# First FFN by sevens: three gates' silus moved behind the rounding of the next weights' sums, low parts of the sums in halves

### Which function is being tuned?

```python
def swiglu(h, w_gate, w_up, w_down):
    return (jax.nn.silu(h @ w_gate) * (h @ w_up)) @ w_down
    ...
        h = rms_norm(x, pre_ffn_g[l])
        x = x + rms_norm(swiglu(h, w_ffn_gate[l], w_ffn_up[l], w_ffn_down[l]), post_ffn_g[l])
```

### Which lines change?

The silu of gates 3, 5 and 7 no longer follows the gate unit; it is issued in the up unit of the same pair, behind the rounding of the second half of the next unit's sums and ahead of the copy of product 5. In these three up units the copy of product 3 is issued behind the rounding of the sums' first half instead of ahead of it. In the six up units of the split pairs the low part of the next unit's sums is made by two instructions of 128x1024 instead of one of 128x2048; the first of them waits only for the rounding of the first half.

```diff
+LATE_SILU = [PARTS[n][1] for n in BY_SEVEN]
...
             def up_out(layer, p):
 
                 u, g, n = unit_of(layer, "up", p), group_of(layer, "up", p), product_index(layer, "up", p)
-                if u + 1 in SEVENS:
+                if layer == 0 and p in SPLIT_PAIRS:
+                    raw_lo(u + 1)
+                    sums_lo(u + 1, 0, 2)
+                    sums_lo(u + 1, 2, 4)
+                elif u + 1 in SEVENS:
                     raw_lo(u + 1)
                     sums_lo(u + 1)
                 else:
...
-            def seven(t, g, n, u, after=None):
+            def seven(t, g, n, u, after=None, late_silu=None):
...
-                product_out(quarter(t, 0, 0), g, 0, n, 3)
+                if late_silu is None:
+                    product_out(quarter(t, 0, 0), g, 0, n, 3)
                 if after is not None:
                     raw(u, 2)
                 if more:
                     sums_first(u)
+                if late_silu is not None:
+                    product_out(quarter(t, 0, 0), g, 0, n, 3)
+                if more:
                     sums_second(u)
+                if late_silu is not None:
+                    silu(0, late_silu)
                 product_out(quarter(t, 1, 1), g, 0, n, 5)
...
                 seven(gate, g, n, u + 1, after)
-                if u + 1 in SEVENS and SEVENS[u + 1][2] != "down" or layer:
+                if layer or p not in LATE_SILU and p - 1 not in LATE_SILU:
                     silu(layer, p)
...
-                seven(up, g, n, u + 1)
+                seven(up, g, n, u + 1, late_silu=p if layer == 0 and p in LATE_SILU else None)
```

### What did one profiled run look like?

The page is one execution under the profiler, slowest core; times in us unless marked ns, Lnnn a source line. Parts: engine busy times, 40 slices in busy tenths (PEclk is TensorE's granted clock), DMA queues, the critical chain, the costliest instruction groups (busy, mean ns, idle before and its releaser), DMA issues.

```text
span 1352.0 us, 20007 instructions
## 1 busy us (share of the span) xinstructions
PE 1330.4 (98%) x8520; PEld 1250.7 (93%) x8520; DVE 901.8 (67%) x1087; ACT 544.6 (40%) x801; POOL 405.6 (30%) x305
## 2 busy tenths in 40 slices
PE   8999999999999999999999999999999999999998
PEld 6999999999999999998988888999999898999997
DVE  6764687879888886566545656568786565655655
ACT  6223353454353534335444224335344252533434
POOL 1720331345545543114001110032133233324315
PEclk9999999999999999999999999999999999999999
DMA  8222232212223223243331422414222122132223
GB/s 305 71 72 63 63 141 67 89 63 94 77 79 94 66 92 94 70 160 128 108 123 63 158 79 92 149 54 156 79 63 94 63 94 94 63 94 84 76 97 134
DMA packets 89369, 132.04 MB, mean 98 GB/s; under 512 B 2416, under 2 KB 69744, under 8 KB 88512
## 3 DMA queue, kind: packets, MB, share of 16 engines
q1 hardware_dynamic: 83984, 108.04, 24.4%
q0 software_dynamic: 3616, 19.76, 4.0%
q10 hardware_dynamic: 1680, 2.96, 0.6%
HBM read 114.99 MB, written 15.76 MB: 97 GB/s over the span
## 4 chain that ended last, share of the span: by engine, by line
PE 84%; DVE 10%; ACT 4%; issue 2%; POOL 1%; ACTq 0%; DVEq 0%; POOLq 0%
PE ps L730 23%; PE ps L721 13%; PE ps L812 11%; PE ps L910 5%; PE ps L1016 5%; PE ps L1324 4%; PE ps L1029 4%; PE ps L767 4%; PE ps L850 2%; PE ps L1093 2%; DVE wl L1551 1%; PE ps L1037 1%; DVE up L1615 1%; PE ps L867 1%; ACT wh L2195 1%
## 5 line engine op out<-in xcount | busy, mean ns | idle before, releaser
L1386 DVE TENSOR_TENSOR wl<-stage,wh 128x2048 fp32r<-128x2048 f32 x46 | 112.4, 2443 | 58.7 <-ACT wh L2176 31.1
L2758 POOL TENSOR_TENSOR wsum_apart<-stage 128x512 f32<-128x512 f32 x26 | 34.9, 1341 | 350.0 <-DVE wl L1551 192.3
L1540 DVE TENSOR_TENSOR wbl<-stage,wbh 128x512 fp32r<-128x512 f32 x126 | 94.7, 784 | 37.8 <-ACT wbh L2185 37.1
L2167 ACT ACTIVATE wh<-stage 128x2048 fp32r<-128x2048 f32 x39 | 74.4, 1908 | 109.8 <-PE ps L721 69.1
L2185 ACT ACTIVATE wbh<-stage 128x512 fp32r<-128x512 f32 x126 | 73.7, 624 | 62.0 <-PE ps L1016 30.2
L1551 DVE TENSOR_TENSOR wl<-wsum_apart,wh 128x2048 fp32r<-128x2048 f32 (+1 forms) x27 | 60.7, 2252 | 33.0 <-ACT wh L2195 33.0
L2268 ACT ACTIVATE gate<-ps 128x320 f32<-128x320 f32 x72 | 31.3, 435 | 125.7 <-PE ps L730 88.9
L2681 POOL TENSOR_TENSOR small<-small 64x5 f32<-64x5 f32 (+1 forms) x10 | 12.2, 1221 | 198.0 <-DVE small L1401 197.9
L812 PE MATMUL ps<-xh,wh 128*128 128x320 f32 x224 | 70.5, 315 | 0.2 <-DVE wl L1386 0.2
L812 PE MATMUL ps<-xh,wl 128*128 128x320 f32 x224 | 69.2, 309 | 0.0
L812 PE MATMUL ps<-xl,wh 128*128 128x320 f32 x224 | 69.2, 309 | 0.0
(11 more groups left out here) (441 smaller groups left out, 4566.7 us busy)
## 6 DMA issues: line engine op xcount, KB each, us to landing
stage<-w_ffn_gate SPq DMA_DIRECT2D x22, 1024.0 KB, 5.4
stage<-w_ffn_up SPq DMA_DIRECT2D x22, 1024.0 KB, 5.3
stage<-w_ffn_down SPq DMA_DIRECT2D x22, 1024.0 KB, 5.1
stage<-w_in_odd SPq DMA_DIRECT2D x12, 1024.0 KB, 5.2
x_spill<-x POOLq DMA_DIRECT2D x3, 2560.0 KB, 10.6
x<-x_spill SPq DMA_DIRECT2D x3, 2560.0 KB, 10.4
stage<-w_in_even SPq DMA_DIRECT2D x4, 1024.0 KB, 5.7
stage<-w_out_even SPq DMA_DIRECT2D x4, 1024.0 KB, 5.0
```

The lines of the kernel that those rows point to most:

```text
L1386: dve.tensor_tensor(wl[:, s].rearrange("p k c -> p (k c)"), stage[:, s, :], f32(wh[:, s].rearrange("p k c -> p (k c)")), ALU.subtract).the ...
L1540: dve.tensor_tensor(of_blocks(vl, u), raw_blocks(u)[j], f32(of_blocks(vh, u)), ALU.subtract)
L2167: act.activation(wsh[:, u % 2, :], flat_stage(u), ACT.Copy).then_inc(w_hi, 1)
L2758: pool.tensor_tensor(s3, a11, a21, ALU.subtract).then_inc(s_sums, 1)
```

### What were the times without the change?

| what | value |
|---|---|
| median of 3 runs | 1353.88 us (1353.25 to 1354.4) |
| the profiled execution | 1353.85 us, its span 1352.0 us |
| TensorE busy over the span | 1330.4 us, 98% |
| VectorE, ScalarE, GpSimd busy | 67%, 40%, 30% |
| granted TensorE clock | 1.00 |
| from 310 to 400 us: TensorE, VectorE, ScalarE busy | 87.93, 77.67, 43.62 us |
| L1551, low part of a unit's four sums, 128x2048 in one piece, at 377.48 us | 2.29 us |
| GpSimd's last sum (L2763) ahead of the rounding at 375.36 us | 371.53 to 372.83 us |

### Faster or slower?

Faster: a run takes 0.51% less time than it did.

The changed kernel took 1347.26 us in the median (1346.68 to 1347.65, 4 runs), the kernel before 1354.14 us on the same chip: ratio 0.9949, interval 0.9935 to 0.9964, or 6.9 us less. The forecast was 1348.9 us and its range began at 1347.6. So it is faster, as forecast, by more than forecast.

A forecast was written before the change was run, and what follows sets the result against it. TensorE was taken to bound the first FFN, standing still for ScalarE's PSUM copies. Halves 4.0 us plus moved silus 1.1 us made 5.1 less: 1353.9 - 5.1 = about 1348.9 us, range 1347.6 to 1351.8.

The forecast's parts named there:

- TensorE's standing still is the end's: In the first FFN's seven-product units, each microsecond TensorE stands still (8.1 us in split pairs) is one of the end.
- Silu held the first copy of the following up unit, 3 x 0.36 = 1.1 us: Split pairs: a 1.28 us silu on ScalarE delays the next up unit's first copy 0.36 us; moving three saves 1.1.
- The quarters start 0.66 us earlier, after that the chain is unchanged, 6 x 0.66 = 4.0 us: Six split-pair up units: with halves, quarters start near 379.03 instead of 379.69, the later chain unchanged; 4.0 us saved.
- More likely is that other waits surface and half of the gain stays: Other waits appear in place of those removed, leaving half the gain; likelier than the 1360 us outcome, no chance of its own.
- The third copy stands behind a wait for GpSimd's sums and holds the fifth product: Three late up units: sums 4 us late hold fifth product 2 us each; halves gaining nothing, 1360 us; unlikely, slowdown 0.03.

### Why the prediction missed its size

The main cause of the outcome is the low part of the weights' sums on VectorE. In one piece it ended 1.12 us after GpSimd had been released for its next sums, and GpSimd's first sum, and everything behind it up to TensorE's restart in the next gate, came about 1 us late. In halves it ended 0.14 us after that release, and 0.95 us ahead of it where the silu was moved as well. With the low part in halves and nothing else changed, the first FFN became 5.8 us shorter, of 6.5 us with the whole change: TensorE's waits in the split gates fell from 7.6 to 1.8 us, as far as they fall in the changed kernel. The moved silus and copies alone did the same thing in three of the six up units and made it 3.4 us shorter, so 5.8 us is what the halves give alone, and not a share that only they could have won.

Point by point:

- "TensorE's standing still is the end's": held. The first FFN up to the end of the split pairs got 6.5 us shorter and the profiled span 6.6.
- "Silu held the first copy of the following up unit, 3 x 0.36 = 1.1 us": the mechanism held, the size was 3 x 0.23 = 0.7 us. It was taken from the length of 84 matmuls, 12.83 us, less a half of 168 in 24.64; the idle time printed at the weight load was the better row.
- "The quarters start 0.66 us earlier, after that the chain is unchanged, 6 x 0.66 = 4.0 us": the step that failed. The forecast let the chain from VectorE's work on the quarters of the up product to the next gate's copies keep its length, and so put the halves at 4.0 us; alone they gave 5.8 us there. The quarters did start 0.61 us earlier against the fifth copy (1.15 us behind its start before, 0.54 after). But the chain behind them was not unchanged. TensorE's restart came 9.61 us after the release of GpSimd's first sum before (378.65 to 388.26) and 8.62 us after it now (375.32 to 383.94): 0.99 us, and (7.6 - 1.8) / 6 = 0.97 us less waiting per gate. The other 0.38 us is in VectorE's add of two quarters, 1.19 us before and 0.81 after.
- Why that add changed: VectorE's instructions with both inputs in SBUF and GpSimd's sums run in turns, not side by side. The end of product 5 releases GpSimd; from then on the chain is sum, quarter add, sum, hidden product, sum, hidden product. With the low part in one piece, that long instruction had the first turn and pushed the whole sequence back by its tail beyond the release, not only by its tail beyond the fifth copy: with 1.12 us of tail GpSimd's first sum took 2.28 us, with 0.21 us (silus and copies moved, low part in one piece) 1.37, with 0.14 us (halves alone) 1.30. The Trainium skill, page "SBUF — State Buffer", section "SBUF: two separate sides", says that such a VectorE instruction and a GpSimd instruction that reads SBUF hold the shared ports for a whole instruction each, so that the other blocks. The traces agree: with GpSimd held back until the hidden products stood, the add took 0.48 us and the product 0.48 instead of 1.58, and VectorE's 128x320 instructions with one input in PSUM took 0.47 to 0.50 us in every kernel. With only that hold, and none of the change, the kernel was 4.4 us faster.
- "More likely is that other waits surface and half of the gain stays": it did not happen to this change. With GpSimd held back in the changed kernel too, something like it did: 1.5 us more were won in the first FFN and given back by the end (ratios to the kernel before 0.9948, and 0.9949 without the hold). With GpSimd held back in the kernel before, the waits behind the silu grew from 0.23 to 0.61 us.
- "The third copy stands behind a wait for GpSimd's sums and holds the fifth product": no such wait appeared; ScalarE ran from the sums' first half straight into that copy (371.74 us) and was idle 0.94 us before the fifth product's.
- The halves and the moved silus were added as if independent. Alone, moving silus and copies made the time 3.2 us less, far more than its 1.1 us term, since the rounding of the sums also ends earlier there and with it the low part. Beside the halves only the 0.7 us behind the silus is left of it. So adding the two terms did no harm here, but the forecast gave no reason for it, and that is luck.
- The time fell out of the forecast's range by 0.3 us (1347.26 against 1347.6). That is less than one of the 0.6 us steps at the changes of sublayer, which come and go without an edit near them. The halves' term was short by 1.8 us, far more than that.

Not settled: what decides, at the changes of sublayer outside the first FFN, whether GpSimd's addition or VectorE's small product has the first turn. Where GpSimd had it, VectorE's instruction took 1.16 us instead of 0.48 and TensorE started again 0.6 us later. The profiled runs with the halves alone, with the silus and copies alone and with only the hold lost 0.6 us so at two later places, and that of the changed kernel at none; each is one run.

### What carries over to other kernels?

When VectorE and GpSimd both work from SBUF, read their ends side by side: if each long instruction of one ends a fixed short time after one of the other, the chain is a sequence of turns, and what counts is when the sequence begins and not how long each instruction seems. Then a long VectorE instruction that reaches past GpSimd's release costs nearly its whole overhang (here 1.12 us of overhang cost the first sum 0.99 us, and 0.21 us cost 0.08), and cutting it in two or rounding its source earlier removes the same overhang once. Read the size of a wait from the idle time printed at the weight loads, one by one, rather than from differences of merged pieces.

### What did the runs show of the hardware?

- The length of a VectorE fp32 instruction of 128x320 with both inputs in SBUF was 0.48 us with GpSimd quiet, 0.81 to 1.58 beside its sums. With one input in PSUM it was 0.47 to 0.50 us in either case. A GpSimd sum of 128x512 took 1.29 us undisturbed and 2.28 us behind VectorE's 128x2048 instruction.
- An fp32 instruction of 128x2048 took 2.29 us and two of 128x1024 took 2.36 to 2.50 us with their waits, so cutting it cost at most 0.2 us of VectorE, which had stood idle for 1.96 us before it.
- The granted TensorE clock fell to 0.66 over 600 to 605 us in the one variant that had no waits left in the split pairs. TensorE had been busy for 4.82 of the 5 us before it at a clock of 1.00. The changed kernel passed the same work at 1.00. The work around it took 1.1 us longer. One profile of one variant is no proof that the shorter chain caused it.
- Two instructions of VectorE and GpSimd that start 0.30 us apart by the trace finished in either order: at the change of sublayer GpSimd's addition of 128x320 took 1.11 us and VectorE's product of 64x320 1.16, or 1.50 and 0.48. Their recorded starts do not tell which went first; the lengths and ends do.
